# Where the first norm's root and shift enter: in h before the first four units, or at their eviction

**Trace summary.** How to read it: one execution, slowest core, us unless ns; L and a number is a source line. 1 busy time by engine, 2 the same in 40 slices (tenths; PEclk the granted TensorE clock), 3 DMA queues, 4 the chain that set the end, 5 groups by cost and what they waited for, 6 DMA issues and landing times.

```text
span 1981.3 us, 23447 instructions
## 1 busy us (share of the span) xinstructions
PE 1951.4 (98%) x9060; PEld 1621.3 (82%) x9060; DVE 1141.8 (58%) x1720; ACT 720.1 (36%) x1068; POOL 212.7 (11%) x245
## 2 busy tenths in 40 slices
PE   6999999999999999999999999999999999999998
PEld 5788888888888888888888888878888888888887
DVE  6665564799857655645864453586554573333335
ACT  5322222454743213224422221356565452223134
POOL 4110100016701000100100000001101000000000
PEclk9999999999999999999999999999999999999999
DMA  8665652322026655722464443233222233322222
GB/s 315 238 214 171 202 198 96 96 89 95 28 70 213 208 183 183 240 77 95 164 202 144 160 158 114 93 101 112 93 88 86 60 105 106 99 92 95 96 80 69
DMA packets 76350, 263.97 MB, mean 133 GB/s; under 512 B 8897, under 2 KB 11073, under 8 KB 76274
## 3 DMA queue, kind: packets, MB, share of 16 engines
q1 hardware_dynamic: 55296, 190.34, 29.1%
q0 software_dynamic: 20256, 72.02, 11.0%
q10 hardware_dynamic: 722, 0.61, 0.1%
HBM read 260.66 MB, written 2.13 MB: 133 GB/s over the span
## 4 chain that ended last, share of the span: by engine, by line
PE 94%; DVE 3%; POOL 1%; ACT 1%; issue 1%; DMA 1%; SPq 0%; DVEq 0%; ACTq 0%; POOLq 0%
PE bank L1495 29%; PE bank L1500 29%; PE bank L1496 29%; PE bank L1943 1%; DVE dve_tmp L1066 1%; PE bank L1960 1%; PE bank L1875 1%; PE bank L1719 1%; DVE h_lo L1057 1%; PE bank L1721 1%; PE bank L1720 1%; PE bank L1932 0%; PE bank L1850 0%; PE bank L1559 0%; DVE wlo L871 0%
## 5 line engine op out<-in xcount | busy, mean ns | idle before, releaser
L1495 PE MATMUL bank<-h_hi,whi 128*128 128x512 f32 x1808 | 711.3, 393 | 7.5 <-DVE wlo L871 4.5
L1496 PE MATMUL bank<-h_hi,wlo 128*128 128x512 f32 x1808 | 705.2, 390 | 0.0
L1500 PE MATMUL bank<-h_lo,whi 128*128 128x512 f32 x1808 | 594.4, 391 | 1.4 <-POOL h_lo L405 1.4
L507 ACT ACTIVATE whi<-wraw 128x1024 fp32r<-128x1024 f32 x338 | 347.0, 1053 | 267.3 <-PE bank L1500 264.0
L871 DVE TENSOR_TENSOR wlo<-wraw,whi 128x1024 fp32r<-128x1024 f32 x324 | 388.8, 1223 | 59.9 <-ACT whi L507 59.6
L1495 PEld LDWEIGHTS bank<-h_hi,whi 128*128 128x128 f32 x1808 | 340.6, 188 | 81.2 <-issue 6.1
L1500 PEld LDWEIGHTS bank<-h_lo,whi 128*128 128x128 f32 x1808 | 340.2, 188 | 74.1 <-POOL h_lo L405 1.8
L1496 PEld LDWEIGHTS bank<-h_hi,wlo 128*128 128x128 f32 x1808 | 340.5, 188 | 68.5
L1495 PE MATMUL bank<-hid_hi,whi 128*128 128x512 f32 (+1 forms) x856 | 328.7, 384 | 0.0
L1500 PE MATMUL bank<-hid_lo,whi 128*128 128x512 f32 (+1 forms) x856 | 328.1, 383 | 0.0
L1496 PE MATMUL bank<-hid_hi,wlo 128*128 128x512 f32 (+1 forms) x856 | 328.0, 383 | 0.0
(11 more groups left out here) (256 smaller groups left out, 1359.1 us busy)
## 6 DMA issues: line engine op xcount, KB each, us to landing
wraw<-in_w_units_dram SPq DMA_DIRECT2D x306, 512.0 KB, 3.5
arena<-in_mod_t_dram POOLq DMA_DIRECT2D x96, 512.0 KB, 4.9
mod_tile<-in_mod_t_dram POOLq DMA_DIRECT2D x32, 512.0 KB, 4.8
wraw<-in_w_units_dram SPq DMA_DIRECT2D x32, 384.0 KB, 3.6
arena<-in_mod_t_dram SPq DMA_DIRECT2D x12, 512.0 KB, 8.5
arena<-in_w_units_dram SPq DMA_DIRECT2D x10, 512.0 KB, 4.6
xT<-in_xt_dram SPq DMA_DIRECT2D x8, 256.0 KB, 4.6
sq<-k_roots POOLq DMA_DIRECT2D x8, 256.0 KB, 3.7
```

The costliest lines, as they stand in the source:

```text
L507: act.activation(whi[:, s % RING, :, :], wraw[:, s % RING, :, :], ACT.Copy).then_inc(hi_ready, 1)
L1495: pe.matmul(dst, whi[:, w, k, :], hi_, start=first, stop=False)
L1496: pe.matmul(dst, wlo[:, w, k, :], hi_, start=False, stop=False)
L1500: return pe.matmul(dst, whi[:, s % RING, k, :], lo_, start=False, stop=last)
```

**Starting point.**

- median of 3 runs: 1982.76 (1982.0 to 1982.88)
- profiled execution: own time, span: 1983.11, 1981.3
- TensorE busy: 1951.4, 98% of the span
- VectorE, ScalarE, GpSimd busy: 1141.8, 720.1, 212.7
- chain that ended last, TensorE's share: 94%
- mean granted clock: 0.998

**Reference program.**

```python
cond = jax.nn.silu(c)
mod = cond @ mod_w[i] + mod_b[i]
sh1, sc1, g1, ... = jnp.split(mod, 9, axis=-1)
h = modulate(rms_norm(x), sh1, sc1)      # h = x * root * (1 + sc1) + sh1
x = x + 0.5 * g1[:, None, :] * swiglu(h, ffn1_w_gu[i], ffn1_w_down[i])
# swiglu: g, u = split(h @ w_gu); (silu(g) * u) @ w_down
```

**Patch.** Units 0 to 3 are multiplied with x times scale alone. ScalarE rounds it (`first_scaled`), VectorE makes its remainder (`first_lower`); all scale columns are worked out before the shift columns. The products of units 0 to 3 are multiplied by the root (spread over the partitions) at eviction (`first_evict`), and the shift's part is added behind that: TensorE multiplies the shift column with the four units' weights (16 matmuls of 512 columns, two rows of output), and four small matmuls turn the rows into columns. From unit 4 on the full h is used, made as in the other norms, its remainder on VectorE. Rounded weights of units 4 and 5 go to tiles 4 to 7 of `hid_hi`, their remainders to those of `hid_lo`. GpSimd makes the remainders of the weights of units 2 to 6.

```diff
...
-    return KT * (1 - t % 2) + t // 2
+    return KT + t if t < KT else t - KT
...
         shift_out = sb("shift_out", [P, 4])
+        shift_split = sb("shift_split", [P, KT, 2], F32R)
         kgain = sb("kgain", [P, 2])
...
+        def fourth(whole, u):
+            return whole[:, 4 + 2 * u:6 + 2 * u, :].rearrange("p a n -> p (a n)").rearrange("p (k n) -> p k n", k=KT)
+        first_hi, first_lo_ = [fourth(hid_hi, u) for u in range(2)], [fourth(hid_lo, u) for u in range(2)]
+        first_full = [piece(n * SEQ, SEQ) for n in range(2)]
+        first_out = [sq[:, 0, :], sq[:, 1, :], piece(D, SEQ), piece(D + SEQ, SEQ)]
+        first_rows = piece(5 * D, SEQ)[0:2, :]
         ahead = [piece(0, D), piece(D, D)]
...
         shift_summed = sem("shift_summed")
+        first_shift, rows_done, rows_kept, columns_done, shift_kept = (
+            sem("first_shift"), sem("rows_done"), sem("rows_kept"), sem("columns_done"), sem("shift_kept"))
         linked = sem("linked")
...
-            for k in range(KT):
-                if k == 1:
-                    first_lo(2)
-                    first_lo(3)
-                pool.wait_ge(h_rounded, k + 1)
-                pool.tensor_tensor(h_lo[:, k, :], sq[:, k % 2, :], h_hi[:, k, :].bitcast(F32), ALU.subtract)\
-                    .then_inc(h_ready, 1)
+            first_lo(2)
+            first_lo(3)
+            pool.wait_ge(hi_ready, 5)
+            pool.wait_ge(lo_ready, 4)
+            pool.tensor_tensor(first_lo_[0], wraw[:, 0, :, :], first_hi[0].bitcast(F32), ALU.subtract).then_inc(lo_ready, 1)
+            pool.wait_ge(hi_ready, 6)
+            pool.wait_ge(lo_ready, 5)
+            pool.tensor_tensor(first_lo_[1], wraw[:, 1, :, :], first_hi[1].bitcast(F32), ALU.subtract).then_inc(lo_ready, 1)
+            pool.wait_ge(hi_ready, 7)
+            pool.wait_ge(lo_ready, 6)
+            pool.tensor_tensor(wlo[:, 2, :, :], wraw[:, 2, :, :], whi[:, 2, :, :].bitcast(F32), ALU.subtract).then_inc(lo_ready, 1)
             for t in range(FFN_TILES[0], FFN_TILES[1]):
...
                     if k < KT - 1:
-                        act.wait_ge(early_used, (KT - 1) * (v - 1) + k + 1)
+                        act.wait_ge(early_used, (KT - 1) * v + k + 1)
                     else:
...
+            def first_scaled(k):
+                act.wait_ge(mod_done, k + 1)
+                act.activation(h_hi[:, k, :], xT[:, k, :], ACT.Copy, scale=modc[:, KT + k:KT + k + 1]).then_inc(early_rounded, 1)
             def first_h(k):
...
                 act.wait_ge(normed, k + 1)
-                if k >= 2:
-                    act.wait_ge(h_ready, k - 1)
-                act.activation(sq[:, k % 2, :], dve_tmp[:, k % 2, :], ACT.Identity, bias=modc[:, k:k + 1], scale=1.0)\
-                    .then_inc(h_full, 1)
-                act.wait_ge(h_full, k + 1)
-                act.activation(h_hi[:, k, :], sq[:, k % 2, :], ACT.Copy).then_inc(h_rounded, 1)
+                if k < KT - 1:
+                    act.wait_ge(early_used, k + 1)
+                else:
+                    act.wait_ge(unit_done, 4)
+                act.activation(h_hi[:, k, :], dve_tmp[:, k % 2, :], ACT.Identity, bias=modc[:, k:k + 1], scale=1.0)\
+                    .then_inc(h_rounded, 1)
+            def first_raised(u):
+                act.wait_ge(raw_in[u], 32)
+                act.activation(first_hi[u], wraw[:, u, :, :], ACT.Copy).then_inc(hi_ready, 1)
...
                             s = up + 2 * q
+                            if f == 0 and s < RING and isinstance(i, int):
+                                act.wait_ge(evicted, s + 1)
+                                act.wait_ge(shift_kept, 1)
+                                act.activation(act_tmp[:, q, :], first_out[2 * q], ACT.Silu,
+                                               bias=shift_out[:, 2 * q:2 * q + 1], scale=1.0).then_inc(act_out, 1)
+                                act.wait_ge(early_gated, q + 1)
+                                act.activation(hid_hi[:, q:q + 1, :], dve_tmp[:, q:q + 1, :], ACT.Copy)\
+                                    .then_inc(hid_rounded, 1)
+                                continue
                             if early and q == 0:
...
                                                scale=1.0).then_inc(act_out, 1)
-                                act.wait_ge(early_gated, f)
+                                act.wait_ge(early_gated, 2 + f)
                                 act.activation(hid_hi[:, bass.ds(h0, 1), :], dve_tmp[:, 0:1, :], ACT.Copy)\
...
             hi(0)
+            first_scaled(0)
             hi(1)
-            first_h(0)
             hi(2)
+            first_scaled(1)
             hi(3)
-            for k in range(1, KT):
+            for k in range(2, KT):
+                first_scaled(k)
+            act.wait_ge(rb_ready, 1)
+            act.activation(ssum[:, :], bank[RB], ACT.Copy).then_inc(rb_kept, 1)
+            first_raised(0)
+            first_raised(1)
+            for k in range(KT):
                 first_h(k)
+                if k == 3:
+                    act.wait_ge(rows_done, 1)
+                    hi(6)
+                if k == 5:
+                    hi(7)
             act.wait_ge(mod_done, MOD_FIRST)
...
                 v, _, column = modulation(st)
-                dve.wait_ge(early_rounded, KT * (v - 1) + d + 1)
+                dve.wait_ge(early_rounded, KT * v + d + 1)
                 dve.scalar_tensor_tensor(out=h_lo[:, d, :], in0=xT[:, d, :], scalar=column[:, d:d + 1],
...
                     if k == 2:
-                        dve.wait_ge(rb_kept, v)
+                        dve.wait_ge(rb_kept, v + 1)
                     dve.scalar_tensor_tensor(out=dve_tmp[:, k % 2, :], in0=xT[:, k, :], scalar=column[:, k:k + 1],
...
                                 .then_inc(early_gated, 1)
+                        elif f == t == 0 and n < 2:
+                            dve.wait_ge(evicted, s + 2)
+                            dve.wait_ge(shift_kept, 1)
+                            dve.scalar_tensor_tensor(out=dve_tmp[:, n, :], in0=first_out[2 * n + 1],
+                                                     scalar=shift_out[:, 2 * n + 1:2 * n + 2], in1=act_tmp[:, n, :],
+                                                     op0=ALU.add, op1=ALU.mult).then_inc(early_gated, 1)
                         else:
...
             dve.wait_ge(cond_spread, 1)
+            def first_lower(k):
+                dve.wait_ge(early_rounded, k + 1)
+                dve.scalar_tensor_tensor(out=h_lo[:, k, :], in0=xT[:, k, :], scalar=modc[:, KT + k:KT + k + 1],
+                                         in1=h_hi[:, k, :].bitcast(F32), op0=ALU.mult, op1=ALU.subtract)\
+                    .then_inc(early_ready, 1)
+            def first_norm(k):
+                if k >= 2:
+                    dve.wait_ge(h_ready, k - 1)
+                dve.scalar_tensor_tensor(out=dve_tmp[:, k % 2, :], in0=xT[:, k, :], scalar=modc[:, KT + k:KT + k + 1],
+                                         in1=ssum[:, :], op0=ALU.mult, op1=ALU.mult).then_inc(normed, 1)
+            def first_rest(k):
+                dve.wait_ge(h_rounded, k + 1)
+                dve.scalar_tensor_tensor(out=h_lo[:, k, :], in0=dve_tmp[:, k % 2, :], scalar=modc[:, k:k + 1],
+                                         in1=h_hi[:, k, :].bitcast(F32), op0=ALU.add, op1=ALU.subtract)\
+                    .then_inc(h_ready, 1)
+            def first_evict(n):
+                dve.wait_ge(unit_done, n + 2 - n % 2)
+                dve.tensor_tensor(first_out[n], bank[n], ssum[:, :], ALU.mult).then_inc(evicted, 1)
             mod_column(0)
+            dve.wait_ge(stat_done, 1)
+            dve.tensor_scalar(var[:, 0, 0:NB], bank[OB][:, 0:NB], 1.0 / D, EPS, ALU.mult, ALU.add).then_inc(var_ready, 1)
+            lo(0)
+            dve.wait_ge(mod_done, 1)
+            first_lower(0)
+            lo(1)
             mod_column(1)
-            spread_rstd(0)
-            def first_norm(k):
-                dve.wait_ge(mod_done, 2 * k + 2)
-                if k >= 2:
-                    dve.wait_ge(h_full, k - 1)
-                dve.scalar_tensor_tensor(out=dve_tmp[:, k % 2, :], in0=xT[:, k, :], scalar=modc[:, KT + k:KT + k + 1],
-                                         in1=bank[RB][:, :], op0=ALU.mult, op1=ALU.mult).then_inc(normed, 1)
-            first_norm(0)
-            lo(0)
-            lo(1)
-            for k in range(1, KT):
-                mod_column(2 * k)
-                mod_column(2 * k + 1)
+            split_roots(0, NB)
+            for k in range(2, KT):
+                mod_column(k)
+                first_lower(k - 1)
+            mod_column(KT)
+            first_lower(KT - 1)
+            for t in range(KT + 1, MOD_FIRST):
+                mod_column(t)
+            dve.wait_ge(mod_done, MOD_FIRST)
+            link(dve.tensor_copy(shift_split[:, :, 0], modc[:, 0:KT]))
```

(73 more changed lines are left out.)

**After the run.** About level: a run takes 0.22% more time than it did.

| | before | changed |
|---|---|---|
| median of 10 runs | 1982.16 (1981.55 to 1983.27) | 1987.03 (1984.05 to 1988.87) |
| profiled execution: own time, span | 1983.11, 1981.3 | 1986.27, 1984.5 |
| TensorE busy | 1951.4 | 1955.3 |
| VectorE busy | 1141.8 | 1157.5 |
| unit 8 starts | 73.54 | 74.71 |

The ratio of the changed kernel to the kernel before is 1.0022, 95% interval 1.0014 to 1.0031: slower by 0.22% (the ratio is that of the means, 1986.70 and 1982.25; the medians lie 4.9 apart). The forecast was 1980.4 with a range to 1984.5. The ten runs of the changed kernel spread over 4.8, the ten before over 1.7.

What follows compares the result with a forecast made beforehand. TensorE was taken as the bound, through when it can go on to unit 8: near 71 instead of 73.4, with VectorE's chain narrowly hidden at 70.3. So 2.4 off 1982.8 gave 1980.4 us, range 1976.8 to 1984.5.

Steps and rivals of the forecast that it cites:

- The figure of 45: On TensorE, before the shift rows: units 0 to 3 and the moved root end near 45, low clock included.
- the low clock until about 27: At TensorE's early start near 17.7: its clock was expected to stay at the low level until about 27.
- TensorE's 71: On TensorE before unit 8: units 6 and 7 end near 71, which is 2.4 earlier than 73.4.
- every stage of the estimate: VectorE's chain before unit 8: columns near 40.6, h and remainders 55, evictions and weight remainder 58, units 8 and 9 70.3.
- 2.4 gained at unit 8: At TensorE's start of unit 8: units 6 and 7 end near 71 instead of 73.4, 0.12% of 1982.8.
- The strongest way to the other side: Before unit 8: low clock past 33 and VectorE's chain slips; unit 8 near 76, 1985; slower by over 0.2%: chance 0.09.

**Why the prediction was wrong.**

The main cause: the change put VectorE's operations on two SBUF inputs at the times at which GpSimd makes weight remainders, and GpSimd blocked them for 5.06 in all. VectorE's chain, on which the start of unit 8 hangs, ended at 74.57; TensorE had stopped for it for 1.84 and went on at the low clock for eight matmuls. With GpSimd's remainders left out, and all else as in the changed kernel, it ended at 69.76 and the kernel took 1979.63, against 1987.03 for the changed kernel.

Point by point:

- TensorE can start near 17.7, units 0 to 3 and the root end near 45, the shift rows take 3.6: it started at 17.33, ended at 44.92, and the rows took 3.68. The figure of 45 was met for other reasons. I had put the low clock until about 27, but the matmuls were 0.43 apart only until 20.1 (where the granted clock reads 1.00 all the same) and 0.23 from 20.5; in its place TensorE waited 1.05, 1.14 and 0.20 for remainders that VectorE delivered late. That the two misses cancelled is luck. The low clock of the kernel before, 0.82 over 30 to 40, did not come back in this trace: the granted clock was 1.00 from 20 to 60.
- Units 4 and 5 end near 60, units 6 and 7 near 71: 61.66 and about 72.9. The four small matmuls took 0.97 where about 0.5 had been put with them, and 0.40 was waited for h; the other 0.8 lies in gaps of up to 0.2.
- VectorE spends 0.66 to 0.75 on a scaled tile or a remainder, and so is through with the remainder of unit 9 near 70.3, which hides just behind TensorE's 71. This is the step that failed. The length was read from a row whose last input was a PSUM bank, and it ran beside a GpSimd operation without delay; I carried it over to `first_lower` and `first_norm`, which read xT and h_hi, or xT and ssum, all in SBUF. In the changed kernel four of these operations were 2.37, 1.67, 1.73 and 2.29 long instead. With GpSimd's remainders left out every stage of the estimate was met within 1.2: all columns at 40.61 (40.6 forecast), h and its remainders at 54.46 (55), two evictions and a weight remainder at 56.79 (58), the remainder of unit 9 at 69.76 (70.3). In the changed kernel these were 42.87, 59.27, 61.60 and 74.57, so only the blocks were missing from it.
- 2.4 gained at unit 8: 1.17 lost there (74.71 against 73.54), and 2.90 lost at the start of unit 10, since eight matmuls behind the stop of 1.84 took 3.42 at the low clock instead of 1.8, which I had not priced behind a stop.
- The strongest way to the other side was named as the low clock holding and VectorE's chain slipping, unit 8 near 76 and 1985. The chain did slip; the low clock came at another place, behind the stop. I gave it too little chance, with a margin of 0.7 between the two engines.

Two more measured sizes. With the first four modulation columns moved behind the weight remainders, so that the stop goes but the blocks stay, the kernel took 1984.01, ratio 1.0008 (0.9998 to 1.0017): the stop and the clock behind it are worth about 3 of the loss. The blocks that are left hold unit 8 at 73.62, where it was before the change (73.54); without them it started at 69.90. With 15 of the 16 shift-row matmuls left out it took 1987.16, no gain for 3.4 less work on TensorE: the time went into waits for h (1.74 and 1.80), and then the granted clock was 0.61 and 0.50 until 66. TensorE reached unit 8 at 76.92, behind VectorE, which was ready at 74.44.

The Trainium skill, SBUF — State Buffer, section "🎯 Summary: rules for kernel authors", says that a VectorE operation with two SBUF inputs and a GpSimd operation that reads SBUF run one after the other, and advises to see which of the two is off the critical path. By that rule GpSimd's five weight remainders, of about 2.5 each, had to be set against VectorE's rows of two SBUF inputs, and the trace agrees (2.37 against 0.74).

What stays open: the two medians are 4.9 apart and the two spans 3.2. A second trace of the changed kernel, 1984.6 long, had unit 8 at 76.30 and no low clock behind its stop of 1.88. Its unit 8 came 1.59 later than in the first, 1.06 by a later start and 0.53 by a block that fell on another operation. The stop repeats in both, but what makes ten runs spread over 4.8 was not settled. The run without GpSimd's remainders multiplies by zeros in their place, and that this has no part in its time was not tried. Nor was it tried to keep the work and only move GpSimd's remainders under VectorE's first sixteen modulation columns, which read PSUM.

**What to carry to other kernels.**

A length read from a trace holds only with its operands: note for each VectorE row whether its inputs are in SBUF or PSUM and what GpSimd does beside it, before the row is used in a sum for moved code. Where two engines' chains end within a microsecond of each other, a small slip of the one that hides is not only its own size: the stop it makes can lower TensorE's clock, as it did in one of two traces here. A chain can be relieved without making it shorter, by putting the work that nobody waits for behind the work that somebody does.

**What the runs showed of the hardware.**

- A blocked VectorE instruction shows as a long instruction, not as idle time: the same remainder of 128 x 512 was 0.74 and 2.37 long in one trace, and TensorE's waits name VectorE alone. All four blocked instructions ended 0.54 or 0.55 behind GpSimd's.
- It reaches small operations as well. A cast of 128 x 8, with one SBUF input, took 2.03 instead of 0.17 while GpSimd made a weight remainder from 42.59 to 44.98, and 1.69 in another trace; in two more it fell at the very end of a remainder and took 0.17. The Trainium skill, SBUF — State Buffer, "Who interferes with whom", counts casts among the operations that can contend for the shared ports when their operands meet its conditions; these rows agree.
- TensorE's clock answered the same stop in two ways: after 1.84 of idle time eight matmuls ran at the low level, 1.2 GHz (granted clock 0.50 over 75 to 78), and after 1.88, in another trace of the same kernel, none did. With 15 of the 16 shift-row matmuls left out, waits of 1.74 and 1.80 were followed by a granted clock of 0.61 and 0.50 over some ten microseconds.
